# Gate units on the unnormalised operand, with the norm's factor applied to their result, in a two-layer decoder step

**Trace summary.** The page is one execution under the profiler, slowest core; times in us unless marked ns, Lnnn a source line. Parts: engine busy times, 40 slices in busy tenths (PEclk is TensorE's granted clock), DMA queues, the critical chain, the costliest instruction groups (busy, mean ns, idle before and its releaser), DMA issues. The chain is left out here.

```text
span 3369.6 us, 51618 instructions
## 1 busy us (share of the span) xinstructions
PE 2907.3 (86%) x20048; PEld 2635.0 (78%) x20048; DVE 1607.7 (48%) x3284; ACT 967.5 (29%) x2085; POOL 166.5 (5%) x118
## 2 busy tenths in 40 slices
PE   5979997996787697999989799979877967799997
PEld 3977786874587687999989687768646967799997
DVE  3344444777464314554243544457674542345523
ACT  1123333550033113222221333346301321322221
POOL 1000000000002002000020000000000120200001
PEclk8979998996588757999989699989856976699998
DMA  5322223652262302333332322155333440123331
GB/s 157 99 97 83 73 67 100 184 181 48 48 177 81 125 10 66 94 88 91 92 82 57 126 82 73 45 176 176 114 72 105 128 150 13 50 71 93 93 92 55
DMA packets 491015, 321.50 MB, mean 95 GB/s; under 512 B 112214, under 2 KB 464796, under 8 KB 490244
## 3 DMA queue, kind: packets, MB, share of 16 engines
q1 hardware_dynamic: 456212, 310.32, 30.9%
q10 hardware_dynamic: 34560, 7.88, 1.1%
HBM read 294.63 MB, written 32.33 MB: 97 GB/s over the span
## 5 line engine op out<-in xcount | busy, mean ns | idle before, releaser
L279 DVE TENSOR_TENSOR w_lo<-w_raw,w_hi 128x1024 fp32r<-128x1024 f32 x296 | 368.7, 1247 | 569.7 <-ACT w_hi L272 569.7
L307 PE MATMUL pg<-act_hi,w_lo 128*128 128x260 f32 x2304 | 483.4, 292 | 72.2 <-DVE act_lo L398 46.7
L307 PE MATMUL pg<-act_hi,w_hi 128*128 128x260 f32 x2304 | 477.2, 290 | 0.0
L307 PE MATMUL pg<-act_lo,w_hi 128*128 128x260 f32 x2304 | 477.2, 290 | 0.0
L272 ACT CAST w_hi<-w_raw 128x1024 fp32r<-128x1024 f32 x296 | 308.9, 1044 | 448.5 <-PE pg L307 349.2
L307 PEld LDWEIGHTS pg<-act_hi,w_lo 128*128 128x128 f32 x2304 | 367.6, 195 | 81.2 <-DVE w_lo L279 36.7
L307 PEld LDWEIGHTS pg<-act_hi,w_hi 128*128 128x128 f32 x2304 | 369.1, 196 | 0.0
L307 PEld LDWEIGHTS pg<-act_lo,w_hi 128*128 128x128 f32 x2304 | 368.3, 196 | 0.0
L1329 DVE COPY pair<-pg 64x256 f32<-64x256 f32 x512 | 218.4, 427 | 113.9 <-PE pg L1425 61.9
L1425 PE MATMUL pg<-pair,w 128*128 128x256 f32 x1024 | 264.6, 381 | 0.0
L1114 PE MATMUL pg<-act_hi,w_lo 128*128 128x260 f32 x768 | 233.5, 304 | 9.3 <-ACT z L1222 9.3
(11 more groups left out here) (437 smaller groups left out, 4734.5 us busy)
## 6 DMA issues: line engine op xcount, KB each, us to landing
ring<-in_cache_kv SPq DMA_DIRECT2D x512, 128.0 KB, 2.3
w_raw<-in_w_ffn_in SPq DMA_DIRECT2D x88, 512.0 KB, 3.8
w_raw<-in_w_in SPq DMA_DIRECT2D x80, 512.0 KB, 3.9
cmem<-in_cache_mem SPq DMA_DIRECT2D x16, 1024.0 KB, 13.2
w_raw<-in_w_ffn_out SPq DMA_DIRECT2D x32, 512.0 KB, 3.9
gate_scratch<-z SPq DMA_DIRECT2D x48, 260.0 KB, 2.0
G<-gate_scratch SPq DMA_DIRECT2D x48, 260.0 KB, 5.4
win<-in_cache_win SPq DMA_DIRECT2D x16, 512.0 KB, 5.4
```

The source lines that it names most:

```text
L279: e.tensor_tensor(w_lo[:, v % 2, :], w_raw[:, v % RING, :], w_hi[:, v % 2, :].bitcast(F32), ALU.subtract).then_inc(w_ready, 1)
L307: mm = e.matmul(pg[:, ts, h, 0:wd], w[:, v % 2, wk], x[:, k0 + k, at:at + wd], start=first and k == 0 and n == 0, stop=last and k == kn - ...
```

**Starting point.**

| | before |
|---|---|
| median of 3 runs (lowest to highest) | 3373.09 us (3364.11 to 3376.91) |
| the profiled execution's own time, and its span | 3371.37 us, 3369.6 us |
| TensorE busy, share of the span | 2907.3 us, 86% |
| VectorE busy | 1607.7 us, 48% |
| ScalarE busy | 967.5 us, 29% |
| mean granted TensorE clock | 0.871 |
| matmuls of gate units (L1114), three groups | 233.5, 220.4 and 219.9 us busy |

**Reference program.**

```python
def rms_norm(x, g):
    x32 = x.astype(jnp.float32)
    y = x32 * lax.rsqrt(jnp.mean(x32 * x32, axis=-1, keepdims=True) + RMS_EPS)
    return (y * g.astype(jnp.float32)).astype(x.dtype)

def mixer_block(h, lp, rel_bias, past):        # h = rms_norm(x, g[0])
    z = h @ lp['w_in']
    q, kv, ng, a, c, mg = jnp.split(z, SPLITS, axis=-1)
    ...
    o_nsa = nsa_attention(q, ...)
    ...
    gm = jax.nn.sigmoid(mg.reshape(B, T, 3, D_MODEL))
    merged = (gm[:, :, 0] * (o_nsa @ lp['w_nsa_out'])
              + gm[:, :, 1] * ((a_b * y_a) @ lp['w_a_out'])
              + gm[:, :, 2] * (y_c @ lp['w_c_out']))
    return merged @ lp['w_o'], ...
```

**Modification.** The compression stage no longer builds `act_n` and no longer rewrites `act_hi` and `act_lo`. It copies the factor, spread over the partitions, from PSUM to a buffer `factor`. VectorE takes each half of a gate unit from PSUM and multiplies it by `factor`; ScalarE applies Tanh in place in SBUF afterwards. TensorE waits for VectorE's read before it writes the bank again. The tiles of gate units 1 to 3 are fetched in the projection stage instead of at the start of the attention stage. In the attention stage the first softmax stands ahead of the first splits on ScalarE and VectorE.

```diff
@@ mix_stage, sync @@
-                load_units(e, v0 + RING + 4, v0 + U_MG + 1)
+                load_units(e, v0 + RING + 4, v0 + U_MG + 4)
@@ compression stage @@
+                factor = sb(outer, "factor", [P, TOK])
...
-                act_n = at(f"act_n{L}", [P, KC, TOK], F32, offset=act_lo_at)
...
 scalar:
-                        whole_high(e, 0, 4)
                         e.wait_ge(pre, 1)
                         e.activation(thp[:], first[:, :, 0:NCH], ACT.Tanh, scale=0.5).then_inc(thd, 1)
-                        whole_high(e, 4, KC)
 vector:
                         e.wait_ge(rn_bc, 1)
-                        for c in range(KC):
-                            e.scalar_tensor_tensor(act_n[:, c, :], xT[:, c, :], N0.gain(c), N0.bc, ALU.mult, ALU.mult).then_inc(rn_t, 1)
+                        e.tensor_copy(factor[:], N0.bc)
...
-                        whole_low(e, 0, 2)
                         e.wait_ge(thd, 1)
...
-                        whole_low(e, 2, KC)
@@ attention stage @@
 sync:
-                        load_units(e, vg + 1, vg + 6)
+                        load_units(e, vg + 4, vg + 6)
 tensor, gate(j):
-                                e.wait_ge(gate_ev, 2 * u + h - 1)
+                                e.wait_ge(gate_read, 2 * u + h - 1)
 vector:
+                        def gate_take(n):
+                            for j in finished(n):
...
+                                half = slice(h * HALF, (h + 1) * HALF)
+                                e.tensor_tensor(gate_slot(u)[:, half], pg[:, 1, h, 0:HALF], factor[:, half], ALU.mult).then_inc(gate_read, 1)
-                        split_lo(e, vg + 1)
                         read(0)
                         normalise(0)
+                        split_lo(e, vg + 1)
                         for n in range(NSTEP):
                             copy(n)
                             if n + 1 < NSTEP:
                                 read(n + 1)
+                            gate_take(n)
                             for j in finished(n):
                                 if j % 4 == 3:
                                     split_lo(e, vg + j // 4 + 2) if j // 4 + 2 <= NG else None
                             if n + 1 < NSTEP:
                                 normalise(n + 1)
                             keep(n)
 scalar, gates(n):
-                                e.activation(gate_slot(u)[:, half], pg[:, 1, h, 0:HALF], ACT.Tanh, scale=0.5).then_inc(gate_ev, 1)
+                                e.wait_ge(gate_read, 2 * u + h + 1)
+                                e.activation(gate_slot(u)[:, half], gate_slot(u)[:, half], ACT.Tanh, scale=0.5).then_inc(gate_ev, 1)
...
-                        split_hi(e, vg + 1)
                         exps(0)
+                        split_hi(e, vg + 1)
```

More of the change, by code:

```diff
@@ L918, in build @@
                 cmp2, ck_ready, cv_ready = (sem(n) for n in ("cmp2", "ck_ready", "cv_ready"))
-                rn_bc, rn_t, rn_hi, rn_lo = (sem(n) for n in ("rn_bc", "rn_t", "rn_hi", "rn_lo"))
+                rn_bc = sem("rn_bc")
                 N0 = S["norm0"]
-                act_n = at(f"act_n{L}", [P, KC, TOK], F32, offset=act_lo_at)
[L923 to L933, removed]
                 def side_by_side(e, kv):
@@ L1014, in build @@
                     "logit", "lg_read", "expd", "ptr", "ptr_used", "pv", "o_read"))
-                probs, ptc_used, gate_half, gate_ev = sem("probs"), sem("ptc_used"), sem("gate_half"), sem("gate_ev")
+                probs, ptc_used, gate_half, gate_read, gate_ev = (sem(n) for n in ("probs", "ptc_used", "gate_half", "gate_read", "gate_ev"))
                 NG, GSLOT, EACH = GATES, 4, 3
@@ L1175, in keep @@
                             e.tensor_copy(oac[r, i, t * P:(t + 1) * P], pa[0][r, 0:P]).then_inc(o_read, 1)
-                        split_lo(e, vg + 1)
+                        def gate_take(n):
+                            for j in finished(n):
+                                u, part = divmod(j, 4)
+                                h, late = divmod(part, 2)
+                                if late == 0:
+                                    continue
+                                if h == 0:
+                                    e.wait_ge(gate_half, u + 1)
+                                    if u >= GSLOT:
+                                        e.wait_ge(g_out[u % GSLOT], 16 * (u // GSLOT))
+                                else:
+                                    e.wait_ge(unit_done, vg + u + 1)
+                                half = slice(h * HALF, (h + 1) * HALF)
+                                e.tensor_tensor(gate_slot(u)[:, half], pg[:, 1, h, 0:HALF], factor[:, half], ALU.mult).then_inc(gate_read, 1)
                         read(0)
                         normalise(0)
+                        split_lo(e, vg + 1)
                         for n in range(NSTEP):
@@ L1214, in gates @@
                                     continue
[L1215 to L1220, removed]
                                 half = slice(h * HALF, (h + 1) * HALF)
-                                e.activation(gate_slot(u)[:, half], pg[:, 1, h, 0:HALF], ACT.Tanh, scale=0.5).then_inc(gate_ev, 1)
+                                e.wait_ge(gate_read, 2 * u + h + 1)
+                                e.activation(gate_slot(u)[:, half], gate_slot(u)[:, half], ACT.Tanh, scale=0.5).then_inc(gate_ev, 1)
                                 if h == 1 and u + 2 <= NG:
                                     split_hi(e, vg + u + 2)
+                        exps(0)
                         split_hi(e, vg + 1)
-                        exps(0)
                         for n in range(NSTEP):
```

**After the run.** The kernel needs nearly the same time, 0.23% less.

The changed kernel takes 3364.73 us, median of 20 runs (3358.75 to 3374.83), against 3372.24 us for the kernel before, also 20 runs. The ratio is 0.9977, 95% interval 0.9970 to 0.9985: faster, but by 7.5 us and not by the 24.7 us of the sum.

A forecast was written before the change was run, and what follows sets the result against it. The prediction took TensorE to set the pace, busy over 94% of the time from 300 to 500 us. Its terms, 7 + 9.7 + 5 + 4 - 1, gave 24.7 us gained, about 3348 us, range 3338 to 3360.

The forecast's parts named there:

- the sum: All forecast terms over both layers, 7 + 9.7 + 5 + 4 - 1: 24.7 us gained, about 3348 us.
- The compression stage, 7 us forecast: Without rewriting act_hi and act_lo, the next stage starts 3.5 us sooner in each layer: 7 us in two layers.
- The wait at the start, 9.7 us: Start of the gates: TensorE's wait for the first probabilities goes in both layers, by earlier tiles and later splits: 9.7 us.
- the clock behind it, 5 us: After the start wait, TensorE's clock stays at 1.00 instead of 0.50: 6 us in layer 0, 2 in layer 1, 5 counted.
- The gates' wait for ScalarE, 4 us to be gained: Gates waited 4.6 us for ScalarE to read their bank; idle VectorE reads sooner: 2 us a layer, 4 us.
- The charge for the product, 1 us: VectorE gets 48 products a layer of about 0.4 us, mostly in idle time, ahead of the next normalisation: 1 us lost.
- The case made for a slower kernel: Each product ahead of the normalisation paid in full: 38 us against 17 gained, some 3394 us; slower by over 0.5%: 0.03.

The follow-up runs named there:

- The kernel with ten dips: The changed kernel with its start put back as before (later tile fetches, first splits ahead of the first softmax): 3375.88 us against 3371.09 us, ratio 1.0009.

**Why the prediction was wrong.**

**The cause, outright.** The start of the gates' stage brought what was forecast, but in the steady steps the change turned two short waits of TensorE, 0.39 and 0.54 us, into one of 1.03 us, and behind six of these the granted clock fell to 0.50 for about 3 us, 1.5 us of time each, 9 us in all. With the product by the factor left out, ScalarE reading the bank as before and all else as changed, the kernel took 3350.95 us, and its steady steps had no dip; with the product kept and the wait removed, by placing the weight split behind the normalisation, it took 3312.37 us, also without a dip there. The changed kernel takes 3364.73. The prediction booked the steady steps at 4 us gained and 1 us lost; in the traces they lost 10.9 us.

**The compression stage, 7 us forecast: right.** Without the rewriting of the operand the Tanh follows its sum 0.03 us later instead of 1.54, and from the first copy to the first gate matmul layer 0 takes 3.8 us less, for 3.5 forecast.

**The wait at the start, 9.7 us, and the clock behind it, 5 us: right.** The first turn (TensorE's transposition of the first probabilities) gained 4.5 us in layer 0 for 5.2 forecast, and the first step, now at 1.00, 3.8 us more by its next copy; in layer 1 the whole start brought 10.0 us. The compression stages and the starts together made 22.5 us for the 21.7 forecast for them. Alone, in the kernel before, the earlier tiles and the earlier softmax took it to 3356.56 us, from 3371.09.

**The gates' wait for ScalarE, 4 us to be gained: this step failed.** The prediction took a wait that vanishes as time that comes back. It named the right fact, that VectorE reads the bank sooner, and the wait did vanish (4.6 us a layer to none). But the step's length was set by another loop: softmax, Tanh, cast, split, normalisation, turn. Both waits lay in it one behind the other, so TensorE only came sooner to the second: the wait for the probabilities grew from 8.6 to 15 us a layer, and the step went from 8.65 to 8.73 us, so nothing of the 4 us came back. The rows for this stood in the trace of before, where TensorE waited 0.39 us for the bank at 447.47 us and 0.54 us for the probabilities at 451.12.

**The charge for the product, 1 us: too small, and of the wrong kind.** The product took the 0.4 us that was estimated (0.42 measured). Directly it costs about 2.2 us in two layers (8 steps a layer longer by 0.09 us, 8 by 0.05). The case made for a slower kernel priced the 96 products in full, at 38 us, and was wrong too: VectorE did nearly all of them in idle time. What neither foresaw is the clock: six dips of 1.5 us in the steady steps of the profiled execution, 9 us. The term for the clock treated it as something that the start alone decides and then "stays at 1.00"; it did not stay.

By the Trainium skill (TensorE: Matmul & The Clock Gate, "A second HAM failure mode: psum-queue depth-cycling"), idle times that were short but frequent between groups of matmuls were enough, in one kernel, to make the clock swing between half and full. The trace agrees: TensorE is busy for 94% of the steady steps and waits at most 1.05 us, yet the dips come. Short and frequent idle times did not always bring them here: the kernel before, with 13.2 us of them a layer in pieces of 0.2 to 0.6 us, had none in its steady steps.

**What is left of the miss.** 22.5 gained less 10.9 lost is 11.6 us, and the medians say 7.5. Other stages add 3.1 us of lead ahead of layer 0's compression stage and take some 6 us after layer 1's attention stage, where the kernel without the product loses as much; these and the rest of the 4 us can't be placed from single executions. The range, 22 us wide, left too little room on its upper side for a clock that falls in the steady steps.

**What to carry to other kernels.**

Before a short wait is booked as gain, follow the next wait on the same engine: if both lie in one loop that another engine closes, removing the first only lengthens the second. Then ask what the engine's program has ahead of the work that the critical engine waits for; here one weight split, moved behind the normalisation in the changed kernel, was worth 52 us, seven times the change itself (what it brings in the kernel before wasn't run). And compare TensorE's waits in the steady part before and after a change, the longest and the sum: here the clock fell with waits of 1.03 us where it had stayed up with 0.6, while the busy share hardly moved.

**What the runs showed of the hardware.**

- The granted clock dipped to 0.50 in steady work at TensorE's busy share of 94%, behind idle times of 1.03 to 1.05 us and once, at the end of a stage, of 0.95 us. In the kernels whose longest such wait was 0.6 us (the kernel before, the one with only the start changed, and the one without the product) a stretch of 270 us had no dip in either layer, nor had the 252 us of the kernel without such waits, with the split behind the normalisation.
- Not every wait of 1.03 us brought a dip. With the steps counted from 0, the first came at step 25 of layer 0 and step 17 of layer 1 in the changed kernel, and at steps 9 and 17 in the kernel with the product and the old start; from then on one came in every fourth step, each time behind the turn of the same kind. Why they begin where they do isn't shown. Nor is it shown whether the single length of the wait counts or the sum: with the two waits merged, the idle time of a stage also rose from 13.2 to 15.0 or 15.1 us.
- The kernel with ten dips spread over 26 us from run to run, the one without these waits over 5 us (12 and 4 runs). But the kernel before spread over 20 us in 17 runs, and its trace has no dip in the steady steps, so the spread isn't shown to come from the dips.
- After the 5.2 us wait at the stage's start, TensorE in the kernel before ran 12 us at 0.50, and 7 us after the 4.5 us wait in layer 1; a dip in steady work lasted only about 3 us.
